# Hybrid decoder block on 8 cores: seven of sixteen input tiles are loaded and normed during the first pair's projections

**Trace summary.** The page is one execution under the profiler, slowest core; times in us unless marked ns, Lnnn a source line. Parts: engine busy times, 40 slices in busy tenths (PEclk is TensorE's granted clock), DMA queues, the critical chain, the costliest instruction groups (busy, mean ns, idle before and its releaser), DMA issues.

```text
span 2746.4 us, 53087 instructions; the slowest of 8 cores (2721.5 to 2746.4 us)
## 1 busy us (share of the span) xinstructions
PE 2530.6 (92%) x20544; PEld 1862.4 (68%) x20544; DVE 1206.7 (44%) x2723; ACT 799.7 (29%) x1519; POOL 102.9 (4%) x197
## 2 busy tenths in 40 slices
PE   1358999997999999997999999999999999999999
PEld 1236566575677777784666667966666666678888
DVE  2332556557555555553112114555555555531111
ACT  3322645544222222232110113543333333310000
POOL 0000000000000000000000000000000000000000
PEclk9999999999999999998999999999999999999999
DMA  8986324242344444436446457364445444466652
GB/s 199 220 145 108 56 58 93 44 100 47 75 98 102 98 103 94 94 91 149 88 88 111 90 93 174 127 144 82 90 86 103 79 81 92 82 126 135 136 125 76
DMA packets 70985, 287.04 MB, mean 105 GB/s; under 512 B 7378, under 2 KB 33362, under 8 KB 44114
## 3 DMA queue, kind: packets, MB, share of 16 engines
q0 software_dynamic: 27792, 195.08, 39.9%
q1 hardware_dynamic: 42948, 88.56, 10.1%
HBM read 457.71 MB, written 20.97 MB: 174 GB/s over the span
## 4 chain that ended last, share of the span: by engine, by line
PE 87%; DMA 7%; DVE 3%; issue 2%; ACT 1%; SPq 0%; DVEq 0%; POOL 0%; ACTq 0%; POOLq 0%
PE ps L568 36%; PE ps L781 12%; PE ps L923 11%; PE ps L881 4%; PE ps L677 4%; PE ps L787 4%; PE ps L681 4%; DMA A<-xw 3%; DMA slab<-w_ada 2%; PE ps L635 2%; PE ps L790 2%; PE ps L622 1%; PE ps L685 1%; PE ps L582 1%; DMA slab<-w_in 1%
## 5 line engine op out<-in xcount | busy, mean ns | idle before, releaser
L568 PE MATMUL ps<-hT,slab 128*128 128x343 bf16 (+2 forms) x6432 | 944.1, 309 | 14.6 <-DMA slab<-w_ret_br 11.3
L568 PEld LDWEIGHTS ps<-hT,slab 128*128 128x128 bf16 x6432 | 624.0, 97 | 329.9 <-issue 15.2
L781 PE MATMUL ps<-slab,hT 128*128 128x256 bf16 x3072 | 361.3, 273 | 0.1
L781 PEld LDWEIGHTS ps<-slab,hT 128*128 128x128 bf16 x3072 | 297.5, 98 | 36.9 <-issue 1.8
L923 PE MATMUL ps<-slab,A 128*128 128x256 bf16 x2816 | 307.6, 273 | 0.0
L923 PEld LDWEIGHTS ps<-slab,A 128*128 128x128 bf16 x2816 | 275.5, 98 | 31.9
L1142 ACT ACTIVATE hT<-ps,A 128x341 f32<-128x341 f32 (+1 forms) x264 | 167.6, 637 | 414.4 <-PE ps L568 348.1
L1550 DVE SCALAR_TENSOR_TENSOR hT<-ps,A,hT 128x341 f32<-128x341 f32 (+1 forms) x264 | 151.2, 573 | 234.3 <-ACT hT L1142 234.3
L977 ACT ACTIVATE A<-ps,C 128x384 bf16<-128x384 f32 (+3 forms) x264 | 137.7, 528 | 138.6 <-PE ps L622 130.0
L1553 DVE SCALAR_TENSOR_TENSOR hT<-ps,A,hT 128x341 f32<-128x341 f32 (+1 forms) x264 | 151.3, 573 | 28.2 <-DVE hT L1550 0.9
L1071 ACT ACTIVATE A<-ps 128x342 f32<-128x342 f32 x96 | 43.6, 456 | 333.8 <-PE ps L568 332.1
(11 more groups left out here) (170 smaller groups left out, 2505.5 us busy)
## 6 DMA issues: line engine op xcount, KB each, us to landing
slab<-w_ada POOLq DMA_DIRECT2D x48, 1024.0 KB, 14.4
slab<-w_in POOLq DMA_DIRECT2D x44, 1024.0 KB, 9.3
slab<-w_up POOLq DMA_DIRECT2D x44, 1024.0 KB, 8.2
A<-xw SPq DMA_DIRECT2D x16, 1024.0 KB, 16.4
A<-rot SPq DMA_DIRECT2D x32, 512.0 KB, 4.9
slab<-w_down POOLq DMA_DIRECT2D x16, 1024.0 KB, 9.6
A<-rot SPq DMA_DIRECT2D x24, 342.0 KB, 3.5
slab<-w_kq POOLq DMA_DIRECT2D x8, 1024.0 KB, 9.0
```

The lines of the kernel that those rows point to most:

```text
L568: i = t.matmul(out, sl[:, kc, m * 128:(m + 1) * 128], rhs(kc), start=kc == 0, stop=kc == nk - 1)
L781: ins = t.matmul(p[:, u * 256:(u + 1) * 256], h_tile(2 * g + u + (8 if what == "g" else 0), kc), sl[:, kc, :], start=kc == 0, stop=kc == N ...
```

**Timings so far.**

- Median of 3 runs: 2856.39 us (2753.2, 2856.39, 2920.67)
- Profiled execution: 2747.91 us
- Its span, slowest core: 2746.4 us
- TensorE busy in the span: 2530.6 us (92%)
- 0 to 180.5 us: TensorE busy: 43.94 us
- 0 to 180.5 us: share of the DMA engines: 0.93
- 180.5 to 265 us (projections of pair 0): TensorE busy: 78.31 us

**Reference program.**

```python
mod = silu(c) @ w_ada + b_ada
shift1, scale1, gate1, shift2, scale2, gate2 = split(mod, 6)
h = rms_norm(x, norm1_g) * (1 + scale1) + shift1
proj = h @ w_in                       # qa, ka, va, qr, kr, vr, gr, gates
qa, ka = rms_norm(heads(qa), q_norm_g), rms_norm(heads(ka), k_norm_g)
ya = moba_attention(qa, ka, heads(va), rel_bias) @ w_attn_br
yr = (head_group_norm(retention(rotary(qr), rotary(kr), vr)) * silu(gr)) @ w_ret_br
x = x + gate1 * ((sigmoid(ga) * ya + sigmoid(gb) * yr) @ w_o)
h2 = rms_norm(x, norm2_g) * (1 + scale2) + shift2
val, gt = split(causal_depthwise_conv(h2 @ w_up), 2)
x = x + gate2 * ((silu(gt) * val) @ w_down)
```

**Modification.** The tiles are taken in the order 7 to 15, then 0 to 6. The first nine are treated before the projections, and all 16 slabs of `w_ada` are used then. The seven others are loaded from the point where the slab of section 0, index 6 has been used; they are normed and transposed after units 3, 5, 7, 8, 10, 11 and 13 of pair 0, with the modulation applied as they leave PSUM. Pair 0 takes its units in another order: q, k and v of the later groups, then k and v of the first four tile pairs. The tile buffers lie over `va[1]` and what follows it. The reciprocal root of the norm is Ln and Exp on ScalarE. Of the 16 later `w_ada` slabs, pair 0 uses three and pair 1 five. Two `w_o` blocks are requested before the second slab of `w_ret_br` instead of the first.

```diff
-MOD2_AT = (2, 5, 9, 12)
+MOD2_AT = ((11, 14, 17), (2, 5, 9, 12, 16), (2, 5, 9, 12), (2, 5, 9, 12))
...
+TILE_ORDER = list(range(7, 16)) + list(range(7))
+PRIOR_AT = {3: 0, 5: 1, 7: 2, 8: 3, 10: 4, 11: 5, 13: 6}
+
+PROJS = [[("q", m, g) for m in range(2) for g in range(3)] + [("k", m, g) for m in range(2) for g in (2, 3)] + [
+    ("v", 0, g) for g in range(4, 8)] + [("k", m, g) for m in range(2) for g in (0, 1)] + [
+    ("v", 0, g) for g in range(4)]] + [PROJ] * 3
...
+def mod2_slab(pair, i):
+
+    k = sum(len(u) for u in MOD2_AT[:pair]) + MOD2_AT[pair].index(i)
+    return 4 - k % 2, k // 2
...
-        xt = [AA.alloc(F32, [128, 2048]) for _ in range(3)]
-        xn = [AA.alloc(BF16, [128, 2048]) for _ in range(2)]
-        assert AA.off <= 40960
-
         AA.off = 0
         qn, kn, BT, va = [0, 0], [0, 0], [0, 0], [0, 0]
         qn[0], kn[0], BT[0] = (AA.alloc(BF16, [128, 2, 1026]), AA.alloc(BF16, [128, 2, 2048]),
@@ -456,6 +481,9 @@
         Y_END = AA.off
         va[0] = AA.alloc(BF16, [128, 16, 2, 129])
         VA0_END = AA.off
+        xt = [AA.alloc(F32, [128, 2048]) for _ in range(3)]
+        xn = [AA.alloc(BF16, [128, 2048]) for _ in range(2)]
+        AA.off = VA0_END
...
-            for i in range(16):
+            def transpose(k, bank):
+                i = TILE_ORDER[k]
                 t.wait_ge(*at("xn", i))
                 for q4 in range(4):
-                    p = claim("xT", i, q4, bank=(i * 4 + q4) % 6)
+                    p = claim("xT", i, q4, bank=bank(q4))
                     for j in range(4):
                         dc = q4 * 4 + j
-                        ins = t.matmul(p[:, j * 128:(j + 1) * 128], xn[i % 2][:, dc * 128:(dc + 1) * 128], ident,
+                        ins = t.matmul(p[:, j * 128:(j + 1) * 128], xn[k % 2][:, dc * 128:(dc + 1) * 128], ident,
                                        start=True, stop=True)
                     ins.then_inc(*tick(PE, "mm", "xT", i, q4))
-                if i in (4, 7, 10, 13):
-                    mod1(i // 3 - 1)
-            for j in range(4, 8):
+
+            for k in range(9):
+                transpose(k, lambda q4: (k * 4 + q4) % 6)
+                if k in (4, 7):
+                    mod1(k // 3 - 1)
+            for j in range(2, 8):
                 mod1(j)
             t.wait_ge(*at("hT", 15, 1))
...
-                        t.wait_ge(*at("va", pair, 7))
+                        t.wait_ge(*at("va", pair, 7 if pair else 3))
...
+            held = {}
             for pair in range(4):
-                for i, (what, m, g) in enumerate(PROJ):
-                    if i in (0, 8, 14):
-                        sl, n = slab("w_in", 0, NKC, {"k": 1024, "q": 0, "v": 2048}[what] + pair * 256)
+                for i, (what, m, g) in enumerate(PROJS[pair]):
+                    if i == unit_of(pair, what, False):
+                        held[what] = slab("w_in", 0, NKC, {"k": 1024, "q": 0, "v": 2048}[what] + pair * 256)
+                    sl, n = held[what]
+                    if pair == 0 and i == 14:
+                        t.wait_ge(*at("hp", 6, 11))
+                        t.wait_ge(*at("hpa", 6, 15))
                     p = claim("proj", pair, i, bank=i % 3)
                     for quarter in range(4):
                         for kk in range(8 if what == "v" else 4):
@@ -686,15 +723,17 @@
                                                hO[:, kc, g * 342:(g + 1) * 342], start=kc == 0, stop=kc == NKC - 1)
                         if quarter == 3:
                             ins.then_inc(*tick(PE, "mm", "proj", pair, i,
-                                               also=[("used", n)] if i in (7, 13, 21) else []))
+                                               also=[("used", n)] if i == unit_of(pair, what, True) else []))
                         for x, j in steps_at(pair, i, quarter):
                             attention_step(x, j)
-                        if quarter == 1 and 1 <= i <= 14:
+                        if quarter == 1 and i and PROJS[pair][i - 1][0] in "kq":
                             ones_mm(pair, i - 1)
-                    if i == 15:
+                    if pair == 0 and i in PRIOR_AT:
+                        transpose(9 + PRIOR_AT[i], lambda q4: 4 + q4)
+                    if i == (15 if pair else 19):
                         gate(pair)
-                    if i in MOD2_AT:
-                        sec, dg = 4 - MOD2_AT.index(i) % 2, 2 * pair + MOD2_AT.index(i) // 2
+                    if i in MOD2_AT[pair]:
+                        sec, dg = mod2_slab(pair, i)
...
-            def norm(i, np_, x, out, landed, key):
-                a.wait_ge(*at(*landed))
-                a.activation(out[0:np_, :], x, AF.Square, accum_out=ssq[0:np_, i:i + 1]).then_inc(
-                    *tick(ACT, "ssq", key, i))
+            def norm(k):
+                i = TILE_ORDER[k]
+                r = rstd[:, i:i + 1]
+                a.wait_ge(*at("xt%d" % (k % 3), i))
+                if k >= 2:
+                    a.wait_ge(*at("mm", "xT", TILE_ORDER[k - 2], 3))
+                a.activation(xn[k % 2], xt[k % 3], AF.Square, accum_out=ssq[:, i:i + 1]).then_inc(*tick(ACT, "ssq", i))
                 a.wait_ge(*prior(ACT))
-                a.activation(rstd[0:np_, i:i + 1], ssq[0:np_, i:i + 1], AF.Sqrt, bias=epsc[0:np_, :],
-                             scale=1.0 / D).then_inc(*tick(ACT, "std", key, i))
+                a.activation(r, ssq[:, i:i + 1], AF.Ln, bias=epsc, scale=1.0 / D).then_inc(*tick(ACT, "lnx", i))
+                a.wait_ge(*prior(ACT))
+                a.activation(r, r, AF.Exp, scale=-0.5).then_inc(*tick(ACT, "rstd", i))
...
+            def prior_affine(i):
+                for q4 in (1, 3):
+                    p, free = got("xT", i, q4)
+                    a.wait_ge(*at("mm", "xT", i, q4))
+                    for j in range(4):
+                        dc = q4 * 4 + j
+                        a.activation(hP[:, dc, i * 128:(i + 1) * 128], p[:, j * 128:(j + 1) * 128], AF.Identity,
+                                     bias=modc[:, 0, dc:dc + 1], scale=A1c[:, dc:dc + 1]).then_inc(
+                            *tick(ACT, "hpa", i, dc, also=[free] if j == 3 else []))
...
+            for k in range(9):
+                norm(k)
+                if k:
+                    raw(TILE_ORDER[k - 1])
+            raw(15)
...
+                    if pair == 0 and i + 1 in PRIOR_AT:
+                        norm(9 + PRIOR_AT[i + 1])
+                    if pair == 0 and i in PRIOR_AT:
+                        prior_affine(PRIOR_AT[i])
...
+            def scaled(k):
+                i = TILE_ORDER[k]
+                v.wait_ge(*at("rstd", i))
+                v.tensor_scalar(xn[k % 2], xt[k % 3], rstd[:, i:i + 1], None, ALU.mult).then_inc(*tick(DVE, "xn", i))
+
+            def prior_affine(i):
+                for q4 in (0, 2):
+                    p, free = got("xT", i, q4)
+                    v.wait_ge(*at("mm", "xT", i, q4))
+                    for j in range(4):
+                        dc = q4 * 4 + j
+                        v.tensor_scalar(hP[:, dc, i * 128:(i + 1) * 128], p[:, j * 128:(j + 1) * 128], A1c[:, dc:dc + 1],
+                                        modc[:, 0, dc:dc + 1], ALU.mult, ALU.add).then_inc(
+                            *tick(DVE, "hp", i, dc, also=[free] if j == 3 else []))
...
-                    for k, h in enumerate((hP, hO)):
+                    for k, h in enumerate((hP[:, :, 896:1024], hO)):
...
+                    if pair == 0 and i + 1 in PRIOR_AT:
+                        scaled(9 + PRIOR_AT[i + 1])
+                    if pair == 0 and i in PRIOR_AT:
+                        prior_affine(PRIOR_AT[i])
+                    if i == (15 if pair else 19):
                         gate(pair)
...
-                if w == "w_ret_br" and c0 == 0:
+                if w == "w_ret_br" and c0 == 256:
...
-            for i in range(16):
-                if i >= 3:
-                    s.wait_ge(*at("xn", i - 3))
-                s.dma_start(out=xt[i % 3], in_=din["xw"][i * 128:(i + 1) * 128, :]).then_inc(
-                    *land("xt%d" % (i % 3), i))
+            for k, i in enumerate(TILE_ORDER):
+                if k >= 3:
+                    s.wait_ge(*at("xn", TILE_ORDER[k - 3]))
+                if k == 9:
+                    s.wait_ge(*at("mm", "mod", 0, 6))
+                s.dma_start(out=xt[k % 3], in_=din["xw"][i * 128:(i + 1) * 128, :]).then_inc(
+                    *land("xt%d" % (k % 3), i))
...
```

More of the change, by code:

```diff
@@ L282, with unit_of, same_buffers @@
 CORE_AT = [0, 1, None, 2, 3, None, 4, 5, None, 6, 7, None, 8, None] + list(range(9, 27)) + [28, 29, 30, 31, 32, None]
+TILE_ORDER = list(range(7, 16)) + list(range(7))
[3 more added lines that the diff above has]
+    ("v", 0, g) for g in range(4)]] + [PROJ] * 3
+def unit_of(pair, what, last):
+    found = [i for i, u in enumerate(PROJS[pair]) if u[0] in what]
+    return found[-1] if last else found[0]
+def same_buffers(pair, i):
```

(75 more changed lines are left out.)

**Estimate beforehand.** Waits for tiles and weight slabs were taken to bound the time before the first projection. Terms -20 + 33 - 11 = +2 us on the profiled 2747.91 us; forecast 2755 us, between 2715 and 2880 us.

**Outcome.** Change in run time: +0.2%.

The changed kernel took 2760.34 us (median of 17 runs, 2754.39 to 3218.54), the kernel before 2753.07 us (median of 17, 2748.03 to 3063.24). The ratio is 1.002, with a 95% interval of 1.0011 to 1.003: about 5 us slower. The 2856.39 us given above for the kernel before was the median of three runs, two of them disturbed; the ratio leaves such runs out. The profiled execution took 2761.54 us, with a span of 2760.0 us.

The account below looks back on a forecast made before the run.

Parts of the forecast that it names:

- the output weights: Late in the kernel: requesting them one slab later removes the 11.3 us wait for the first w_ret_br slab, 11 us gained.
- the sum for pair 0: Pair 0: 13 us of tile transposes, 10 us of waiting before them and 10 us of slab waits, 33 us more.
- the slab ring: Pair 0, four slab places: two waits like the present 10.38 us, less the one there now, 10 us more.
- the transposes: Pair 0: seven late tiles at 1.86 us each cost 13 us of TensorE.
- the waiting beside them: Pair 0: Square and scaling before each late tile's transposes add 1 to 2 us of waiting each, 10 us.
- The gain at the start: Before the first projection: nine tiles instead of sixteen save 20 us, so projections start near 160 us, not 180.5.
- The tiles in pair 0: Pair 0: seven late tiles cost 13 us of transposes and 10 us of waiting for Square and scaling.
- The strongest way to a slower kernel: Pair 0: late-requested last four tiles hold projections 8 us each, ending near 2780 us; over 2% slower given 0.05.

Follow-up runs that it names:

- with the ring free: Changed kernel with one modulation slab moved from pair 0 to pair 1: 2732.9 us; with all sixteen tiles ahead of the projections as well: 2728.13 us.

**Why the prediction was right in kind and wrong in the sum.**

The prediction said no change: 2755 us, 20 us gained at the start, 33 us lost in pair 0, 11 us gained at the output weights, a sum of +2 us. The kernel got slower by 0.2% (ratio 1.002, interval 1.0011 to 1.003), 2760.34 against 2753.07 us. "No change" is thus missed by a small, clear loss. Its 2755 us also stood far below the 2856.39 us first stated for the kernel before; it was built on the profiled execution of 2747.91 us, which is near the 2753.07 us of 17 runs. That execution and the sum of +2 us give 2750 us; the other 5 us of the forecast come from no term.

**The step that failed is the sum for pair 0.** It was put at 33 us more, and 39.6 us were measured (86.2 to 125.8 us; 39.0 us over the eight cores). Two terms were too small: the slab ring, 10 us forecast and 14.2 us measured, and the lower clock of the projections, put at nothing and 5.5 us. That the total came as near as 3 us is in part luck: the output weights gave more than forecast, about 14 us instead of 11, and the transposes were put 5 us too high, which hid that the waiting beside them was put 4 us too low.

**Main cause.** The 20 us that fewer tiles save ahead of the projections are spent twice inside pair 0, the projections of the first pair of heads, which grew from 86.2 to 125.8 us: on two late slab requests (20.3 us of waits where there had been 6.1), and on handling seven tiles in a stage where TensorE was nearly always busy. The later request of the output weights gives about 14 us back on the slowest cores. Runs separate the causes. With one modulation slab moved out of pair 0 the changed kernel fell from 2757 us (1.002 x 2751.5 us) to 2732.9 us; with the tiles put back ahead of the projections it took 2749.89 us; with both, 2728.13 us; with the later output weights alone, added to the kernel before, the ratio was 0.9943 (15.7 us). In steps: -15.7 us for the output weights; from there to the kernel with the new order of units and slabs and all tiles first +14 us (2751.5 x 0.9943 = 2735.8, to 2749.9); from there to the changed kernel, by the late tiles, +7 us. That these three make the measured +5 us proves nothing, since each step starts where the last one ends. The check comes from the traces: over the eight cores the start is 18.5 us shorter, pair 0 39.0 us longer, pair 1 with its extra modulation slab 2.1 us longer, the part with the output weights 9.8 us shorter, the stretch between these two 1.1 us longer. That is +13.9 us, and these two traces lie 13.6 us apart: the signs and places are right. One is the longest counted execution of the changed kernel and the other one of the shortest of the kernel before, so the sizes overstate the measured +5 us, which stands between the medians.

**The gain at the start (forecast 20 us): right.** Projections began at 160.3 instead of 180.5 us (18.5 us earlier over the eight cores). Seven tiles of 1 MB at 3.2 us per MB of the DMA engines' time, 22 us less what the first late ones take back, was close to the right price. The load of the first projection slab took 29.55 us instead of 24.72, since three of the late tiles were requested beside it, at 136.8 to 137.7 us; with all tiles ahead of the projections it took 24.90 us. The Trainium skill, "DMA: Bandwidth & Descriptors", Issuing engines are not separate DMA queues, says that transfers started by different engines run on the same 16 DMA engines and interleave. The trace agrees: when little else was under way, a slab took 9.88 us.

**The slab ring (forecast 10 us more): right in place, too small.** Weight slabs pass through four places. The prediction found both waits from the order of their users alone: the slab at unit 17 needs the place that unit 17 frees, and pair 1's first slab the place that unit 21 frees. They were 10.1 and 10.2 us with TensorE wholly idle. The one wait before was a 10.4 us load of which TensorE idled about 6 us, since part of the next unit filled it. That is +14.2 us: the forecast set the whole load time of the one wait before against them, not the time that TensorE stood. The granted clock fell to 0.71 and 0.67 in the waits and was 0.88 between them. Moving one slab out of the pair was worth 24 us. The waits come from the new order of units, in which the k slab is used up to unit 17, and not from the tiles: with all tiles ahead of the projections they still stood, with 8.3 and 10.7 us.

**The tiles in pair 0 (forecast 13 us of transposes and 10 us of waiting): the sum about right, the parts wrong.** The transposes took 7.9 us, not 13: sixteen took 1.86 us at the start, where TensorE was mostly idle, and as little as 1.05 us inside the projections. Idle time outside the slab waits was 14.6 us (1.0 before), not 10. The forecast counted Square and scaling, and left out that ScalarE also has to modulate eight pieces of each tile and norm q and k: it was busy 45.8 us of 58. With the norm of each late tile one unit earlier, the 7.8 us of waits for scaled tiles vanished, 6.8 us of waits for ScalarE came instead, and the kernel took 2750.01 to 2751.78 us in four of five executions; with the modulation of the late tiles left out it took 2750.36 and 2748.29 us, against 2757.

**The clock inside pair 0 (not forecast).** The same q, k and v products took 81.2 us instead of 75.7, at granted clocks of 0.88 to 0.97 instead of 0.95 to 1.00 outside the wait of before. That the idle time lowers the clock is shown by the kernel with one slab moved out: without the two waits the granted clock at the place of the second was 1.00. The four terms of pair 0 are the transposes, the other idle time, the ring and the clock: 7.9 + 13.7 + 14.2 + 5.5 us = 41.3 us, less 0.9 us for the modulation slab that left the pair, 40.4 us; measured: 39.6 us, since busy times of groups overlap a little, against a forecast of 33.

**The output weights (forecast 11 us): right in kind, too small.** The wait of 11.3 us went, and with it the stretch behind it at a granted clock of 0.52. The kernel with this edit alone was 15.7 us faster (interval 10.7 to 20.6); in its trace the cores whose wait had been 10.9 us on average gained 13.8 us, those with 6.3 us gained 7.5. The forecast took a wait for its length alone.

**The strongest way to a slower kernel** (late tiles arrive late and hold up pair 0 by 8 us each, 2780 us) did not come: no wait for a late tile's load stands in pair 0, and the last of them was requested at 198.6 us, with the DMA engines at a share of only 0.29 from 200 to 218 us.

**What to carry to other kernels.**

Work moved from a stage bound by transfers into a stage bound by TensorE has to be cheaper there than the transfer time that it frees, on every engine: here, with the ring free, 21.0 us of start were paid with 26.7 us on one core, and 18.5 with 26.1 us in the mean of eight. When the order of users in a ring of buffers changes, write down for each load which user frees its place; a load whose place is freed by the unit just before its own use stands in full on the path. Price an idle gap of TensorE above its length, since the products behind it run at a lower clock: here 10.9 us of gap cost 13.8. A sum of steps that runs through a chain of measured kernels always closes; compare stage by stage in the traces, over all cores, to see whether the causes are the right ones.

**What the runs showed of the hardware that was not expected.**

An idle gap of TensorE of 10.9 us on average cost 13.8 us when taken out, one of 6.3 us cost 7.5 us; the granted clock was 0.67 within it and 0.52 in the 6 us behind it. The same gap differs between the cores of one execution: 5.7 to 7.5 us on four of them, 10.5 to 11.3 us on the others. With two gaps of 10.1 and 10.2 us gone the kernel was 24 us faster, with a granted clock of 0.88 between them before and 1.00 at that place after. The transposes of one tile took 1.86 us in a stage with TensorE mostly idle and 1.05 to 1.30 us between projections; the rows give a granted clock of 1.00 from 139 to 142 us, around one that took 1.86 us, so the recorded clock does not explain it, and no run here does.
